# Modulation products of a hybrid encoder layer moved from VectorE to TensorE, in four column strips

### Which function is being tuned?

```python
mod = jnp.einsum('bd,de->be', jax.nn.silu(c), w_ada) + b_ada        # D x 3D
shift, scale, gate = jnp.split(mod, 3, axis=-1)
h = _rmsnorm(x, norm_g) * (1 + scale[:, None]) + shift[:, None]
z = jnp.einsum('btd,de->bte', h, w_in)
q, k, v, f_logit, g_a, glu_in, g_b, m_a, m_b = jnp.split(z, _split_points(), axis=-1)
...
logf = jax.nn.log_sigmoid((f_logit + b_f).astype(jnp.float32))      # 8 logits per frame
...
x = x + gate[:, None] * out
```

### What was edited?

- **Modulation on TensorE.** `ada_rows(g, q)` multiplies each landed piece as it lies in the ring. silu(c) is the stationary operand: `c_pad` holds per row block a matrix of 128 x 32 with silu(c) in column 0 and zeros beside it. The piece's 1024 columns are cut into four of 256, and each is multiplied into another strip of 32 output partitions of one bank, so that row 32 j of the bank holds the sums of strip j. Strips 0 and 1 belong to the piece's first row block, 2 and 3 to its second. They are plain f32 products and add up over the group's eight pieces.
- **From rows back to columns.** `rows_out(g)` (VectorE) copies 128 x 256 out of PSUM into `mod_rows`; `mod_columns(g)` (TensorE) turns them into 4 columns by two products with `pick`, which also adds the two row blocks. `mods(g)` reads the columns from there.
- **GpSimd leaves the first stage.** `x_normed`, `hidden_low` and the `w_lo` of the key pieces are VectorE's.
- **Order of the stream and of TensorE.** The key pieces stand ahead of the group's pieces 4 and 7 (before: behind 1 and 4). On TensorE the first key piece is multiplied within the next group, around its last two ada pieces, and the second one behind `mod_columns`.
- **Forget logits in one block.** All 32 products (both parts of h, 16 row blocks, 512 columns) stand behind the last key piece; `f_rows` is copied once.

The core of the diff (the lines of semaphores, of buffers' places and of waits renamed with them are left out):

```diff
+KEYS_AT = (4, 7)
+ADA_DVE = ()
+ADA_PE = tuple(q for q in range(PIECES) if q not in ADA_DVE)
+ADA_PE_LATE = ADA_PE[-2:]
+TC = 32
+MOD_AT = 2 * P
...
         for q in range(PIECES):
+            if g and q in KEYS_AT:
+                stream.append(("kv0", g - 1, KEYS_AT.index(q)))
             stream.append(("ada", g, q))
-            ready = (1, 4) if g > 1 else (4, 6)
-            if g and q in ready:
-                stream.append(("kv0", g - 1, ready.index(q)))
...
+            pool.memset(c_pad[:], 0.0).then_inc(padded, 1)
...
+            act.activation(c_pad[:, 0:KT, 0:1], c_silu[:].unsqueeze(2), ACT.Copy).then_inc(cpad_ready, 1)
...
+            def rows_out(g):
+
+                dve.wait_ge(*rows_finished(g))
+                if g > 1:
+                    dve.wait_ge(mod_cols, g - 1)
+                dve.tensor_copy(mod_rows[:, g % 2], ps[:, B_SS, 0:2 * P]).then_inc(rows_ready, 1)
...
+                    if not ADA_DVE:
+                        hidden_low(2 * g - 2)
+                    x_normed(2 * g)
+                    lo(WHERE["kv0", g - 1, 0])
+                    hidden_low(2 * g - 1)
+                    lo(WHERE["kv0", g - 1, 1])
+                rows_out(g)
+                x_normed(2 * g + 1)
+                mods(g)
...
+            def ada_rows(g, q):
+
+                n = WHERE["ada", g, q]
+                if q == ADA_PE[0]:
+                    pe.wait_ge(cpad_ready, 1)
+                    pe.wait_ge(padded, 7)
+                    if g:
+                        pe.wait_ge(mod_ready, g)
+                pe.wait_ge(*slot_landed(n))
+                for j in range(4):
+                    kk, half = j // 2, j % 2
+                    mm = pe.matmul(ps[TC * j:TC * (j + 1), B_SS, 0:2 * P], c_pad[:, CK * q + kk], w_raw[:, n % RING, 2 * P * j:2 * P * (j + 1)],
+                                   start=(q == ADA_PE[0]), stop=(q == ADA_PE[-1] and not ADA_DVE))
+                mm.then_inc(ada_used, 1)
...
+            def mod_columns(g):
+
+                pe.wait_ge(rows_ready, g + 1)
+                for i in range(2):
+                    mm = pe.matmul(ps[:, B_SS, MOD_AT + i:MOD_AT + 4:2], mod_rows[:, g % 2, P * i:P * (i + 1)], pick[:], start=True, stop=True)
                 mm.then_inc(mod_cols, 1)
...
+            for g in range(GROUPS):
+                if g > 1:
+                    first_keys(2 * g - 3, range(KV0))
+                for q in ADA_PE:
+                    if q == ADA_PE_LATE[0] and g:
+                        first_keys(2 * g - 2, range(KV0 // 2 + 1))
+                    ada_rows(g, q)
+                if g:
+                    first_keys(2 * g - 2, range(KV0 // 2 + 1, KV0))
+                mod_columns(g)
+            for k in range(KT - 3, KT):
+                first_keys(k, range(KV0))
+            pe.wait_ge(wf_ready, 1)
+            pe.wait_ge(mod_ready, GROUPS)
+            for k in range(KT):
+                for m, x in enumerate((h_hi, h_lo)):
+                    mm = pe.matmul(ps[0:F_ROWS, B_SS], wf[:, k], x[:, k], start=(k == 0 and m == 0), stop=(k == KT - 1 and m == 1))
+            mm.then_inc(f_done, 1)
```

More of the change, by code:

```diff
@@ L1177, in _ @@
             pe.wait_ge(sqx_used, KT - 1)
-            pe.matmul(ps[:, B_SS], ones[:], rstd_x[:], start=True, stop=True).then_inc(x_summed, 1)
+            pe.matmul(ps[:, B_KV], ones[:], rstd_x[:], start=True, stop=True).then_inc(x_summed, 1)
             def keys_first(n):
@@ L1188, in frames_first @@
                 return ((parts[0], hi), (parts[1], hi), (parts[0], lo))
-            def mod_sums(g):
-                pe.wait_ge(ada_step, KT * (g + 1))
-                if g:
-                    pe.wait_ge(mod_ready, g)
-                else:
-                    pe.wait_ge(rms_root, 1)
-                if g >= 2:
-                    pe.wait_ge(f_rows_ready, g - 1)
-                for m in range(4):
-                    for i in range(2):
-                        mm = pe.matmul(ps[:, B_SS, m:m + 1], ada_acc[:, g % 2, i, P * m:P * (m + 1)], ones[:, 0:1], start=(i == 0), stop=(i == 1))
-                mm.then_inc(mod_cols, 1)
@@ L1205, in _ @@
-            mod_sums(0)
-            for k in range(KT):
-                g, i = k // 2, k % 2
-                n = WHERE["kv0", g, i]
-                pe.wait_ge(kv0_lo_ready, k + 1)
-                if k == 0:
-                    pe.wait_ge(g_ready, 2)
-                if g < GROUPS - 1:
-                    pe.wait_ge(h_lo_ready, k + 1)
-                else:
-                    pe.wait_ge(h_lo_last, i + 1)
-                for j in range(KV0):
-                    if i and j == (KV0 // 2 if g else 0) and g < GROUPS - 1:
-                        mod_sums(g + 1)
+            def ada_rows(g, q):
[11 more added lines that the diff above has]
+                mm.then_inc(ada_used, 1)
+                if q == ADA_PE[-1]:
+                    if ADA_DVE:
+                        pe.wait_ge(ada_step, CK * len(ADA_DVE) * (g + 1))
+                        for j in range(4):
+                            kk, half = j // 2, j % 2
+                            mm = pe.matmul(ps[TC * j:TC * (j + 1), B_SS, 0:2 * P], c_pad[:, KT], ada_acc[:, g % 2, kk, 2 * P * half:2 * P * (half + 1)],
+                                           start=False, stop=True)
+                        mm.then_inc(rows_done, 1)
@@ new lines, in mod_columns, with first_keys @@
+            def mod_columns(g):
+                pe.wait_ge(rows_ready, g + 1)
+                for i in range(2):
+                    mm = pe.matmul(ps[:, B_SS, MOD_AT + i:MOD_AT + 4:2], mod_rows[:, g % 2, P * i:P * (i + 1)], pick[:], start=True, stop=True)
+                mm.then_inc(mod_cols, 1)
+            def first_keys(k, banks):
+                n = WHERE["kv0", k // 2, k % 2]
+                if 0 in banks:
+                    pe.wait_ge(lo_ready, SPLIT[n] + 1)
+                    pe.wait_ge(h_lo_ready, k + 1)
+                    if k == 0:
+                        pe.wait_ge(g_ready, 2)
+                for j in banks:
@@ L1243, in turn @@
                 if what == "f":
-                    pe.wait_ge(f_rows_ready, GROUPS)
+                    pe.wait_ge(f_rows_ready, 1)
                     pe.wait_ge(v0_kept, 2)
                     for st in range(ST):
-                        half, first = st // 2, P * (st % 2)
                         for m in range(2):
-                            row = 32 * half + H * m
-                            mm = pe.matmul(ps[:, B_TURN, H * st:H * (st + 1)], f_rows[:, first:first + P], ident[0:F_ROWS, row:row + H], start=(m == 0), stop=(m == 1))
+                            mm = pe.matmul(ps[:, B_TURN, H * st:H * (st + 1)], f_rows[:, P * st:P * (st + 1)], ident[0:F_ROWS, H * m:H * (m + 1)], start=(m == 0), stop=(m == 1))
                 elif what == "v":
```

174 lines of the change are left out of this document (77 added, 97 removed).

### What does the profiler show before the change?

One profiled execution on the slowest core, in us unless ns is written; L12 is line 12 of the kernel. 1 busy time (PEld: TensorE's weight loads), 2 busy tenths in 40 slices (PEclk: granted clock), 3 DMA queues, 4 the chain that ended last, 5 costly groups with the idle time before them and its releaser, 6 DMA issues. The chain is left out here.

```text
span 696.3 us, 7897 instructions; the slowest of 8 cores (678.2 to 696.3 us)
## 1 busy us (share of the span) xinstructions
PE 600.7 (86%) x2758; PEld 425.6 (61%) x2758; DVE 586.4 (84%) x614; ACT 372.0 (53%) x443; POOL 244.2 (35%) x185
## 2 busy tenths in 40 slices
PE   6126966988899899898897899899999999889997
PEld 4025855776766677666665677566667556446664
DVE  3998999999669979769989688977796798589996
ACT  4321222222675754827454465837576896376764
POOL 2154676464200000059999002999920000000000
PEclk9656998788999999999999999999999999979999
DMA  8995697497999899879854999945899999999994
GB/s 249 324 331 177 197 318 276 154 292 230 325 323 321 245 321 302 295 209 296 318 202 171 283 285 314 317 160 193 285 311 320 308 335 331 235 361 337 331 339 174
DMA packets 56733, 193.08 MB, mean 277 GB/s; under 512 B 9913, under 2 KB 10297, under 8 KB 56034
## 3 DMA queue, kind: packets, MB, share of 16 engines
q1 hardware_dynamic: 56694, 192.58, 85.2%
HBM read 191.22 MB, written 1.34 MB: 277 GB/s over the span
## 5 line engine op out<-in xcount | busy, mean ns | idle before, releaser
L695 ACT ACTIVATE w_hi<-w_raw 128x1024 fp32r<-128x1024 f32 (+1 forms) x242 | 246.2, 1047 | 196.4 <-DMA w_raw<-in_w 96.8
L863 DVE TENSOR_TENSOR w_lo<-w_raw,w_hi 128x1024 fp32r<-128x1024 f32 x226 | 287.3, 1303 | 68.6 <-ACT w_hi L695 67.6
L678 POOL TENSOR_TENSOR taps<-ext,conv_w 128x296 f32<-128x296 f32 x62 | 75.1, 1213 | 168.4 <-DVE ext L1023 163.8
L890 DVE SCALAR_TENSOR_TENSOR ada_acc<-w_raw,c_silu,ada_acc 128x512 f32<-128x512 f32 x112 | 124.1, 1169 | 1.8 <-DMA w_raw<-in_w 1.7
L1395 PE MATMUL ps<-w_hi,h_hi 128*74 128x512 f32 (+1 forms) x288 | 115.8, 402 | 2.6 <-DVE w_lo L863 2.6
L1395 PE MATMUL ps<-w_hi,h_lo 128*74 128x512 f32 (+1 forms) x288 | 113.4, 394 | 0.0
L1395 PE MATMUL ps<-w_lo,h_hi 128*74 128x512 f32 (+1 forms) x288 | 113.4, 394 | 0.0
L684 POOL TENSOR_TENSOR acc<-taps,acc 128x296 f32<-128x296 f32 x58 | 76.4, 1318 | 0.0
L1220 PE MATMUL ps<-h_hi,w_hi 128*128 128x512 f32 x112 | 50.6, 452 | 12.0 <-POOL h_lo L656 9.0
L1395 PEld LDWEIGHTS ps<-w_hi,h_hi 128*74 128x74 f32 (+1 forms) x288 | 43.3, 150 | 25.5 <-DVE w_lo L863 3.9
L1395 PEld LDWEIGHTS ps<-w_lo,h_hi 128*74 128x74 f32 (+1 forms) x288 | 43.1, 150 | 23.8 <-issue 0.2
(11 more groups left out here) (194 smaller groups left out, 873.3 us busy)
## 6 DMA issues: line engine op xcount, KB each, us to landing
w_raw<-in_w SPq DMA_DIRECT2D x322, 512.0 KB, 7.8
w_raw<-in_w_kv SPq DMA_DIRECT2D x16, 448.0 KB, 9.5
past_v<-in_past_v SPq DMA_DIRECT2D x8, 576.0 KB, 8.4
x_t<-in_x SPq DMA_DIRECT2D x4, 1024.0 KB, 11.0
past_k<-in_past_k SPq DMA_DIRECT2D x8, 512.0 KB, 7.2
b_gate<-in_b_gate SPq DMA_DIRECT2D x1, 512.0 KB
x_own<-in_x_own SPq DMA_DIRECT2D x1, 512.0 KB
out_y<-y_out SPq DMA_DIRECT2D x4, 128.0 KB
```

Source lines behind the costliest of these rows:

```text
L678: pool.tensor_tensor(taps[:, w % 2], ext[:, four, w:w + OWN], conv_w[:, four, w:w + 1].broadcast_to([P, HC, OWN]), ALU.mult).then_inc(conv ...
L695: act.activation(w_hi[:, s % PARTS, 0:w], w_raw[:, n % RING, 0:w], ACT.Copy).then_inc(hi_ready, 1)
L863: dve.tensor_tensor(w_lo[:, n % RING, 0:w], w_raw[:, n % RING, 0:w], w_hi[:, s % PARTS, 0:w].bitcast(F32), ALU.subtract).then_inc(lo_ready, 1)
L890: ins = dve.scalar_tensor_tensor(out=dst, in0=w, scalar=c_silu[:, k:k + 1], in1=dst, op0=ALU.mult, op1=ALU.add)
```

### How fast was the old version?

| what | value |
|---|---|
| median of 3 timed runs | 704.02 us (703.88 to 704.28) |
| span of the profiled execution, slowest core (7) | 696.3 us |
| spans of the eight cores | 678.2 to 696.3 us |
| busy: PE, DVE, ACT, POOL | 600.7, 586.4, 372.0, 244.2 us |
| bytes read from HBM by this core, mean rate | 191.22 MB, 277 GB/s over the span |
| mean granted TensorE clock | 0.929 of 2.4 GHz |

### What did the forecast say?

VectorE was taken to bound stage one, and TensorE after the change at 17.7 us a group. Stage two would start at 181 instead of 194.4 us, 13.5 earlier: 704.0 - 13.5 = 690.5 us, range 667 to 716.

### What happened to the run time?

New time over old: 0.965, so faster.

| | before | after |
|---|---|---|
| median of 4 timed runs each, in turns on one chip | 704.15 us (703.88 to 705.84) | 678.97 us (678.86 to 679.14) |
| span of the profiled execution: slowest core, mean of 8 | 696.3, 687.6 us | 677.2, 670.0 us |
| a modulation group (second to eighth, all cores) | 18.2 to 18.9 us | 15.4 to 15.7 us |
| start of stage two, mean of 8 cores | 193.2 us | 170.4 us |

The ratio is 0.965 (95%: 0.962 to 0.968), so the changed kernel is faster by 3.5%, 25.2 us. The forecast was 690.5 us: right in direction and inside its range, but 11.5 us too high, and not by the mechanism that it held likeliest.

A forecast was written before the change was run, and what follows sets the result against it.

The forecast's parts named there:

- the mechanism that it held likeliest: Stage one: strips overlap two at a time, TensorE is the bound at 17.7 us a group; 690.5 us, chance 0.46.
- What bounded the kernel: Stage one before the change: VectorE is the bound, busy 125.3 of 134.0 us, at 19.1 us a group.
- The price of what VectorE gets: Stage one: GpSimd's former work and PSUM copies cost VectorE about 7 us a group, 13.5 at GpSimd's prices.
- The price of a piece on TensorE: Stage one: four products on four strips cost 0.88 us a piece, the middle between 0.44 and 1.76.
- Rival C: Stage one: strips run one after another, 24.8 us a group, stage two 41 us later, 745 us; chance 0.17.
- Rival B: Stage one: all four strips overlap, DMA bounds a group at 15.3 us, stage two at 161, 671 us; chance 0.29.
- The start: First groups: reciprocal at 26.3 us, first scale at about 36 instead of 47.4, second mod_columns at 53.
- rival D: Stage one: strips overlap in twos but the clock is partly at half, 711 to 732 us; chance 0.08.
- The forget block: Behind the last key piece: 32 products of 512 columns take 7.4 us and cost nothing overall.
- A: Stage one: two strips at a time, TensorE the bound at 17.7 us a group, 690.5 us (686 to 697); chance 0.46.
- Stage two unchanged: After stage one: work and length stay as before, with up to 2 us of the lead given back.
- What lies around the span: Outside the profiled span: timed median 704.0 less span 696.3 is 7.7 us, taken as unchanged.

The follow-up runs named there:

- e4: Kernel before with only GpSimd's stage-one work moved to VectorE, the modulation products staying on VectorE; 677.8 us, ratio 0.9731 to the kernel before.
- e8: The kernel of e4 timed again in another comparison (only GpSimd's stage-one work moved to VectorE); 686.04 us, ratio 0.9747 to the kernel before.
- e10: Changed kernel with a piece's four products on one strip, the next piece on another, 128 instead of 256 columns each; 671.0 us, 0.962 of the kernel before.
- e9: Changed kernel with a piece's four products on two strips in turn, the next piece on the other two; 669.5 us, 0.960 of the kernel before.
- e1: Changed kernel with all four products of a piece on one strip, neighbouring pieces on different ones; 705.0 us, ratio 1.0115 to the kernel before.
- e2: Changed kernel loading only half of each modulation piece and using it twice, all instructions kept; 655.8 us, ratio 0.9409 to the kernel before.
- e7: Changed kernel with the forget products back in the groups as before, f_rows added up by VectorE; 675.1 us, ratio 0.9598 to the kernel before.
- second comparison: Runs on one chip of the kernel before (703.6 us), the changed kernel again (679.34 us, ratio 0.9665), e8, e7 and another variant.

### Why the forecast came out too high, step by step

**What bounded the kernel: right.** VectorE's products are gone and its wait with them. What the forecast didn't use is why VectorE had been so slow: it read 0.70 us beside an idle GpSimd and 1.17 on the mean and drew nothing from the pair. GpSimd beside it was the reason (e4, e8 and the trace of before), and over a third of the products' time was due to it (15.5 for 9.8 us a group).

**The price of what VectorE gets: right.** Forecast about 7 us a group. Shown 2 x 1.09 (w_lo; 1.4 each was assumed) + 2 x 0.69 + 2 x 0.68 + 0.42 + 0.7 = 6.0:

```profile
L861 DVE TENSOR_TENSOR w_lo<-w_raw,w_hi 128x896 fp32r<-128x896 f32 x16 | 17.5, 1092 | 41.8 <-ACT w_hi L688 41.6
...
L901 DVE TENSOR_TENSOR h_lo<-x_t,h_hi 128x512 fp32r<-128x512 f32 x16 | 11.0, 689 | 15.2 <-ACT h_hi L723 15.2
L896 DVE TENSOR_TENSOR x_t<-x_t,rstd_x 128x512 f32<-128x512 f32 x16 | 10.9, 683 | 0.0
```

**The price of a piece on TensorE: the step that failed.** The text called 0.88 us a choice: the middle between 0.44 and 1.76, by the picture that never more than two records are under way. Both ends were priced right. With all four strips at once a piece takes 0.43 us, and on one strip the records of 256 columns start 0.216 us apart, which is the 0.22 read from the earlier trace rows; e10 has 0.109 for 128 columns, read there as 0.11. The picture between them failed. The second record of a product does wait for its strip, but no other strip waits with it: the four start within 0.02 us of one another. So TensorE's group is 14.2 us and not 17.7, and the bound is the DMA engines' and not TensorE's. What two at a time would look like is e9's piece by itself, 1.06 us for 0.64.

Rival C (24.8 us, 745) had the right price of a strip, too; its condition, one record after another across strips, is not what this kernel does. e1 comes nearer to it but stays at 19.5 us, with the time of before, since its neighbouring pieces still overlap. The Trainium skill's figure of 2.38 for three column tiles (TensorE: Matmul & The Clock Gate, Part 3: Packing small matmuls) stood nearer to the truth than the middle did: by the starts of records, four strips give 0.216 / 0.054 = 4.0 over one here.

**Rival B was the case, and its sum was 8 us too fast.** TensorE's group of 14.2 us: right, 14.23 in e2. The group bound by DMA: 15.3 forecast, 15.5 measured. Stage two at 161 forecast, 170.4 measured on the mean, 171.0 on core 3. On core 3 the 10 us are these: 5.3 MB instead of 5.7 are in at 22 us (239 GB/s), and the rest comes at 320 instead of 334 GB/s, the rate of a stretch of 25 us that does not hold over 120: (44.2 - 5.3) / 0.321 = 121 us, the last at 143 instead of 137. The last piece's strips start at 146.1 though; the 3 us between weren't taken apart (several pieces are on the way at once, 8.9 us each, so the last ada piece shares the engines with what follows it). The rest is small: from the start of the last `mod_columns` at 148.8 to 171.0 us it is 22.2 us, forecast 21.9, and the forecast's 2 us from the last piece to it are 2.7.

**The start: about 3 us late.** Reciprocal at 28.1 us (forecast 26.3, when the root would be ready; the root itself came later), first scale at 38.8 (36), second `mod_columns` at 55.7 (53). It had no effect on the end, since the DMA engines worked on through it.

**The clock (rival D): right to leave out.** The forecast had one stretch at half clock, 8 us long, up to about 45. From 30 us on the trace has two, from 32 to 42 us and from 45 to 52, with the full clock between them, though TensorE was idle for most of 42 to 46. From 52 us on it stayed whole to the end of the stage, though TensorE idled in every group:

```profile
36.00:38.00 2.00, 1.45 (x12) 0.50 1.03 369
...
42.00:44.00 2.00, 0.41 (x8) 1.00 1.01 325
...
50.00:52.00 2.00, 2.00 (x6) 0.50 1.01 295
54.00:56.00 2.00, 2.00 (x12) 1.00 0.97 271
...
78.00:80.00 2.00, 1.42 (x18) 1.00 0.99 324
```

**The forget block: its length right, its cost not.** 32 products, the first at 163.65 us and stage two's at 170.99, 7.3 us. "It costs nothing overall" was true only for a kernel bound by TensorE, as A was; in B's world the groups have slack that the block no longer uses, and it costs the 5.1 us by which e7's tail is shorter, 4.5 us at the start of stage two.

**Stage two unchanged: right, as far as the timed executions tell.** 2 us were allowed to be given back. The one trace of each kernel shows 5 (22.8 at the start, 17.6 at the end), the timed executions of the second comparison none.

**What lies around the span: not 7.7 us.** The forecast took 704.0 - 696.3 = 7.7 us as fixed. In the profiled execution of after it is 679.0 - 677.2 = 1.8, and it is 1.7 to 1.8 in every execution of the kernel before in the three comparisons. So the profiled execution of before took about 698 us, 6 less than its timed ones, and the two numbers should not have been subtracted. That is also why the traces alone show a gain of only 19.1 us on the slowest core where the timed runs show 25.2. The forecast was not hurt by it, since it took its 13.5 us off the timed median.

### What carries over to other kernels?

Before pricing a new form of product, find out which other engine bounds the stage next and at what slack: here any price up to about 0.6 us a piece ((15.5 - 10.7) / 8) gives the same time, as the DMA engines set 15.5 us. When two parts of a change relieve one bound, their gains don't add; try each alone. A mean price over a run of mixed neighbours is not a price: read the starts of a piece that stands alone. One profiled execution is not a median, so check a small lead against the timed spans of several. A block moved to the tail because it "costs the same" costs its whole length as soon as the loop that it left has slack.

### What did the runs show of the hardware?

- Four f32 products on the four strips of 32 output partitions, all with 128 rows and different stationary operands, stream at once: 0.054 us a record of 256 columns. On one strip records start 0.216 us apart (0.109 for 128 columns), whether one, two or four strips are at work.
- A VectorE product of 128 x 512 takes 0.74 us with GpSimd idle and 1.84 us on the mean when GpSimd's tensor instructions run beside all of it; GpSimd's own 128 x 896 take 2.16 us beside an almost idle VectorE and 2.59 beside a busy one.
- Eight cores reading at once hold 320 to 325 GB/s each for 99 us at a DMA share of 1.00; 333 to 337 were read in stretches of 13 to 26 us.
